# Output projection of the recurrent mixers in three fp32r products, with the recurrence's preparation reordered

### What does this kernel compute?

```python
def second_block(x, positions, ...):
    for l in range(DEPTH):                                    # DEPTH = 2
        x = x + 0.5 * swiglu(rmsnorm(x, ffn1_norm[l]), ...)
        h = rmsnorm(x, mix_norm[l])
        u = h @ w_in[l]
        ...
        y_conv = short_conv_mixer(c_x, c_b, c_c, conv_w[l])
        y_rwkv = rwkv7_mixer(rw_r, rw_k, rw_v, ...)
        y_ret = retention_mixer(rt_q, rt_k, rt_v, rt_g, positions, ret_gn_g[l])
        y_mla = mla_mixer(ml_qa, ml_kva, positions, ...)
        x = x + jnp.concatenate([y_conv, y_rwkv, y_ret, y_mla], axis=-1) @ w_out[l]
        x = x + 0.5 * swiglu(rmsnorm(x, ffn2_norm[l]), ...)
    return rmsnorm(x, final_norm)

def rwkv7_mixer(...):                                         # for each of two directions
    decay = jnp.exp(-jnp.exp(-jax.nn.softplus(-(w0 + jnp.tanh(wd) @ w2)) - 0.5))
    a = jax.nn.sigmoid(a0 + ad @ a2)
    k_dir = heads(k * (1.0 + (a - 1.0) * k_a))
    y = y + rwkv7_scan(rh, k_dir, vh, kk, heads(a), heads(decay), rev)
```

### What does the change do?

The outputs `oT` and the weights of the four units are split into high and low parts, and each product becomes three fp32r matmuls. The casts and subtractions are spread over the mixers: unit 0 while the last input products run, unit 1 in the retention part, unit 2's high part in the latent part, the rest after the solve's levels. High parts lie in buffers that are free at that time. In the recurrence's preparation the constant fills move into the latent part; the scale of the decay moves into the exponentials; `pr_kd`'s scaling moves from VectorE to ScalarE; the exponentials come ahead of the copies of `rw_g` and `rw_v`; `rw_ks` and `rw_PC` are made after `rw_prep`. The next feed-forward's first unit is split in halves inside the normalisation at the end instead of after it.

```diff
+        def act_mix_split(u, halves=(0, 1)):
+            nc.scalar.wait_ge(*mix_loaded(act_ring, u))
+            s = (act_ring.next + u) % SLOTS
+            for c in halves:
+                last = nc.scalar.copy(mix_hi(act_ring, u, c), ring[:, s, c * D:(c + 1) * D])
+            if 1 in halves:
+                last.then_inc(high_ready, 1)
+        def dve_mix_split(u, halves=(0, 1)):
+            nc.vector.wait_ge(high_ready, dve_ring.units + u + 1)
+            ...
+                last = nc.vector.tensor_tensor(ring_lo[:, s, cols], ring[:, s, cols],
+                                               mix_hi(dve_ring, u, c).bitcast(F32), ALU.subtract)
+        def act_mix_o(u, halves=slice(0, 2)):      # high part of oT
+            ...
+        def dve_mix_o(u, halves=slice(0, 2)):      # low part of oT
+            ...
+        def pe_mix_part(r, u, c, t, n, start, stop):
+            ...
+            return products(psum[:, 4 + 2 * t + n, :], mix_o_hi(r, u)[:, c, tok], oT_lo[:, 2 * u + c, tok],
+                            mix_hi(r, u, c)[:, at:at + 512], ring_lo[:, s, c * D + at:c * D + at + 512],
+                            start=start, stop=stop)
 # pe_rwkv
-            pe_project_some(slots, (0,), last_units=False)
-            pe.wait_ge(rw_sig, 2 * (l + 1))
+            pe_mix_unit(pe_ring, 0, first=True, final=False)
+            pe.wait_ge(rw_sig, 8 * (l + 1))
 ...
-            pe_project_some(slots, (1,), first=False)
+            pe_mix_unit(pe_ring, 1, first=False, final=True)
 ...
             def latent_rows(part):
-                return pe.matmul(psum[:, 4 + 2 * t + n, :], oT[:, 4 + c, t * P:(t + 1) * P],
-                                 ring[:, s_two, c * D + n * 512:c * D + (n + 1) * 512], start=(c == 0), stop=False)
+                return pe_mix_part(pe_ring, 2, c, t, n, start=(c == 0), stop=False)
 ...
-            pe_project_some(slots, (3,), first=False, ready=(rw_half, rw_done), value=l + 1, halves=2)
+            pe_mix_unit(pe_ring, 3, first=False, final=True, halves=2)
 # act_rwkv, after the eight sigmoids
+            act.preload_act_table(ACT.Exp)
+            act.drain()
+            for dp in range(4):
+                last = act.activation(pr_kd[:, dp, :], pr_a[:, dp, :], ACT.Identity, scale=col(l, V_KA + c),
+                                      bias=rw_om[:, c:c + 1])
+            last.then_inc(rw_made, 1)
+            act.wait_ge(rw_L, 2 * l + 1)
+            act.activation(pr_E1, pr_L, ACT.Exp, scale=-HALF).then_inc(rw_made, 1)
+            act.activation(pr_E2, pr_L, ACT.Exp, scale=HALF).then_inc(rw_made, 1)
+            act.wait_ge(rw_L, 2 * l + 2)
+            act.activation(pr_E3, pr_lw, ACT.Exp, scale=-HALF).then_inc(rw_made, 1)
             act.wait_ge(rw_gv, 2 * l + 1)
             act.copy(rw_g.rearrange("p c n -> p (c n)"), psum[:, 0, :])
             act.wait_ge(rw_gv, 2 * l + 2)
-            act.copy(rw_v.rearrange("p t n -> p (t n)"), psum[:, 2, :])
-            act.preload_act_table(ACT.Exp)
-            act.wait_ge(rw_L, l + 1)
-            act.activation(pr_E1, pr_L, ACT.Exp).then_inc(rw_exps, 1)
 ...
 # dve_rwkv, in the levels of the solve
+                if lv == 1:
+                    dve_mix_o(2)
+                if lv < 5:
+                    dve_mix_split(2 + (lv - 1) // 2, halves=((lv - 1) % 2,))
 ...
 # dve_rwkv, at the end
+                if c:
+                    dve_mix_o(3, slice(0, 1))
                 v.tensor_tensor(oT[:, 6 + c, :], rw_y[:, c, :], rw_g[:, c, :], ALU.mult)\
                  .then_inc((rw_half, rw_done)[c], 1)
+            dve_mix_o(3, slice(1, 2))
+            dve_next_half(l, 1)
```

More of the change, by code:

```diff
@@ L272, in build_kernel @@
         oT = place("oT", plan["oT"], [P, KC, SEQ])
+        oT_lo = place("oT_lo", plan["oT"], [P, KC, SEQ], F32R)
         ring = place("ring", plan["ring"], [P, SLOTS, UNIT])
@@ L2379, in build_kernel @@
         rw_act, rw_pre, rw_sig, rw_kraw = sem("rw_act"), sem("rw_pre"), sem("rw_sig"), sem("rw_kraw")
-        rw_L, rw_exps, rw_prep = sem("rw_L"), sem("rw_exps"), sem("rw_prep")
+        rw_L, rw_made, rw_prep = sem("rw_L"), sem("rw_made"), sem("rw_prep")
         rw_mats, rw_masked, rw_N, rw_T0 = sem("rw_mats"), sem("rw_masked"), sem("rw_N"), sem("rw_T0")
@@ L2496, in body @@
                         dve_split(m // 3 + 2, i)
+                    if n == 4 and m == 2:
+                        dve_mix_split(0)
             dve_row_scale(6)
@@ L2500, in dve_take_inputs, with mix_hi @@
             dve_conv(l)
+            dve_ring.take(U_CHUNKS // 3)
             body(0, 4, 24)
+        xT_lo_flat = xT_lo.rearrange("p k n -> p (k n)")
+        xT_top = xT_hi[:, 4:8, :].rearrange("p k n -> p (k n)")
+        SPARE = slice(2 * D, 3 * D)
+        def mix_hi(r, u, c):
+            slot = lambda j: (r.next + j) % SLOTS
+            if u == 0:
+                return ring_lo[:, slot(c), SPARE]
+            if u == 2:
+                return xT_top if c else ring_lo[:, slot(2), SPARE]
+            return xT_lo_flat[:, c * D:(c + 1) * D]
@@ new lines, in mix_o_hi, with mix_loaded @@
+        def mix_o_hi(r, u):
+            if u == 0:
+                return xTr_lo[:, 6:8, :]
+            at = 2 * D + (512 if u == 2 else 0)
+            return ring_lo[:, (r.next + 3) % SLOTS, at:at + 512].rearrange("p (c n) -> p c n", c=2)
+        def mix_loaded(r, u):
+            s = (r.next + u) % SLOTS
+            return ring_full[s], 16 * (r.count[s] + 1)
+        def act_mix_split(u, halves=(0, 1)):
[5 more added lines that the diff above has]
+                last.then_inc(high_ready, 1)
@@ new lines, in dve_mix_split @@
+        def dve_mix_split(u, halves=(0, 1)):
+            nc.vector.wait_ge(high_ready, dve_ring.units + u + 1)
+            s = (dve_ring.next + u) % SLOTS
+            for c in halves:
+                cols = slice(c * D, (c + 1) * D)
+                last = nc.vector.tensor_tensor(ring_lo[:, s, cols], ring[:, s, cols],
+                                               mix_hi(dve_ring, u, c).bitcast(F32), ALU.subtract)
+            if 1 in halves:
+                last.then_inc(low_ready, 1)
+        def act_mix_o(u, halves=slice(0, 2)):
+            n = halves.stop - halves.start
+            nc.scalar.copy(mix_o_hi(act_ring, u)[:, halves, :], oT[:, 2 * u + halves.start:2 * u + halves.stop, :])\
+              .then_inc(o_high, 1)
+            act_u.o += 1
@@ new lines, in dve_mix_o @@
+        def dve_mix_o(u, halves=slice(0, 2)):
+            dve_u.o += 1
+            nc.vector.wait_ge(o_high, dve_u.o)
+            k = slice(2 * u + halves.start, 2 * u + halves.stop)
+            nc.vector.tensor_tensor(oT_lo[:, k, :], oT[:, k, :], mix_o_hi(dve_ring, u)[:, halves, :].bitcast(F32),
+                                    ALU.subtract).then_inc(o_low, 1)
+        def pe_mix_part(r, u, c, t, n, start, stop):
+            s = (r.next + u) % SLOTS
+            tok, at = slice(t * P, (t + 1) * P), n * 512
+            return products(psum[:, 4 + 2 * t + n, :], mix_o_hi(r, u)[:, c, tok], oT_lo[:, 2 * u + c, tok],
+                            mix_hi(r, u, c)[:, at:at + 512], ring_lo[:, s, c * D + at:c * D + at + 512],
+                            start=start, stop=stop)
@@ new lines, in pe_mix_unit @@
+        def pe_mix_unit(r, u, first, final, halves=1):
+            pe = nc.tensor
+            s = (r.next + u) % SLOTS
+            pe.wait_ge(low_ready, r.units + u + 1)
+            for c in range(2):
+                if u == 3 or c == 0:
+                    pe.wait_ge(o_low, pe_u.o + u + c + 1)
+                for t in range(TILES):
+                    for n in range(2):
+                        last = pe_mix_part(r, u, c, t, n, start=first and c == 0, stop=final and c == 1)
+                        if final and c == 1 and (t, n) in ((0, 1), (0, 0), (1, 0))[:2 * halves - 1]:
+                            last.then_inc(acc_ready, 1)
+            last.then_inc(ring_free[s], 1)
@@ L2632, in dve_retention @@
                 last.then_inc(rt_decayed, 1)
+            dve_mix_o(0)
+            dve_mix_split(1)
         def dve_retention_out(l):
@@ L2666, in act_retention @@
             act.preload_act_table(ACT.Sqrt)
+            act_mix_split(1)
             act.wait_ge(ml_made, 3 * l + 1)
@@ L2728, in act_latent @@
             act.copy(ml_k[0:HD], psum[0:HD, 6:8, :].rearrange("p b (h n) -> p (b h) n", h=2)).then_inc(ml_copied, 1)
+            act_mix_split(2)
+            act.wait_ge(*mix_loaded(act_ring, 3))
             for h in range(MIX_HEADS):
@@ L2737, in act_latent @@
             act.copy(ml_v.rearrange("p t n -> p (t n)"), psum[:, 3, :]).then_inc(ml_copied, 1)
+            act.wait_ge(rt_done, l + 1)
+            act_mix_o(1)
             for h in range(MIX_HEADS):
@@ L2744, in dve_latent @@
             cos, sin = both(rope[RR, 2, :]), both(rope[RR, 3, :])
+            v.tensor_scalar(rw_om, col(l, V_KA, 2), -1.0, 1.0, ALU.mult, ALU.add)
             v.wait_ge(ml_kr_ready, l + 1)
@@ L2753, in dve_latent @@
```

(118 more changed lines are left out.)

### Where does the old version spend its time?

The page is one execution under the profiler, slowest core; times in us unless marked ns, Lnnn a source line. Parts: engine busy times, 40 slices in busy tenths (PEclk is TensorE's granted clock), DMA queues, the critical chain, the costliest instruction groups (busy, mean ns, idle before and its releaser), DMA issues.

```text
span 2041.4 us, 34461 instructions
## 1 busy us (share of the span) xinstructions
PE 1981.7 (97%) x14306; PEld 1688.6 (83%) x14316; DVE 1395.8 (68%) x1943; ACT 997.5 (49%) x1142; POOL 21.1 (1%) x36
## 2 busy tenths in 40 slices
PE   9999999999999999999999989999999999889998
PEld 7999987777896877788899686888888899677887
DVE  5455556788887679766755766777777755757776
ACT  4544446676675667644452514444544532415443
POOL 1000000000000000000000000000000000000000
PEclk9999999999999999999999999999999999999999
DMA  8545514789233679555554103555455543104553
GB/s 286 168 158 175 191 71 186 271 316 355 77 141 136 235 274 368 188 191 192 190 187 150 58 34 122 186 185 185 185 186 185 202 170 114 63 3 165 185 187 111
DMA packets 42071, 358.85 MB, mean 176 GB/s; under 512 B 4831, under 2 KB 4975, under 8 KB 8160
## 3 DMA queue, kind: packets, MB, share of 16 engines
q1 hardware_dynamic: 38720, 341.93, 45.3%
q0 software_dynamic: 3232, 15.19, 2.4%
HBM read 355.98 MB, written 1.12 MB: 175 GB/s over the span
## 4 chain that ended last, share of the span: by engine, by line
PE 81%; DVE 7%; ACT 5%; DMA 4%; DVEq 1%; issue 1%; SPq 0%; ACTq 0%
PE psum L942 15%; PE psum L480 15%; PE psum L481 14%; PE psum L482 14%; PE psum L944 8%; DMA ring<-moe_w 4%; PE psum L2871 3%; DVE ring_lo L1182 1%; ACT ring_hi L1177 1%; PE psum L866 1%; PE psum L1759 1%; ACT ring_hi L1208 1%; PE psum L1772 1%; PE psum L1787 1%; PE psum L3000 1%
## 5 line engine op out<-in xcount | busy, mean ns | idle before, releaser
L942 PE MATMUL psum<-xT_both,ring_hi 128*128 128x512 f32 x1344 | 478.6, 399 | 2.5 <-DVE xT_both L691 1.3
L494 DVE TENSOR_TENSOR ring_lo<-ring,ring_hi 128x3072 fp32r<-128x3072 f32 (+1 forms) x120 | 398.5, 3321 | 92.7 <-ACT ring_hi L488 92.4
L944 PE MATMUL psum<-xT_both,ring_lo 128*128 128x256 f32 x1344 | 377.1, 281 | 0.0
L488 ACT CAST ring_hi<-ring 128x3072 fp32r<-128x3072 f32 (+1 forms) x120 | 327.2, 2730 | 87.1 <-DMA ring<-mix_w 76.7
L942 PEld LDWEIGHTS psum<-xT_both,ring_hi 128*128 128x128 f32 x1344 | 252.5, 188 | 65.5 <-issue 3.3
L482 PE MATMUL psum<-xT_both,ring_lo 128*128 128x256 f32 x960 | 271.3, 283 | 0.0
L944 PEld LDWEIGHTS psum<-xT_both,ring_lo 128*128 128x128 f32 x1344 | 253.8, 189 | 2.8
L1182 DVE TENSOR_TENSOR ring_lo<-ring,ring_hi 128x2048 fp32r<-128x2048 f32 x86 | 196.0, 2289 | 41.9 <-ACT ring_hi L1177 41.5
L996 ACT COPY scratch<-psum 128x512 f32<-128x512 f32 x84 | 49.4, 588 | 292.1 <-PE psum L944 291.9
L482 PEld LDWEIGHTS psum<-xT_both,ring_lo 128*128 128x128 f32 x960 | 183.8, 191 | 0.0
L1177 ACT CAST ring_hi<-ring 128x2048 fp32r<-128x2048 f32 x86 | 163.8, 1914 | 20.4 <-DMA ring<-moe_w 20.2
(11 more groups left out here) (473 smaller groups left out, 3707.4 us busy)
## 6 DMA issues: line engine op xcount, KB each, us to landing
ring<-ff_w SPq DMA_DIRECT2D x88, 1536.0 KB, 6.5
ring<-moe_w SPq DMA_DIRECT2D x94, 1024.0 KB, 6.8
ring<-mix_w SPq DMA_DIRECT2D x20, 1536.0 KB, 6.6
ring<-dil_qk SPq DMA_DIRECT2D x23, 1024.0 KB, 4.9
ring<-proj_w SPq DMA_DIRECT2D x16, 1024.0 KB, 4.9
ring<-dil_v SPq DMA_DIRECT2D x8, 1536.0 KB, 6.6
ring<-sb_w SPq DMA_DIRECT2D x8, 1536.0 KB, 7.1
scratch<-rel_dram POOLq DMA_DIRECT2D x16, 384.0 KB, 4.4
```

The costliest lines, as they stand in the source:

```text
L488: nc.scalar.copy(ring_hi[:, s, 0:floats], ring[:, s, 0:floats]).then_inc(high_ready, 1)
L494: nc.vector.tensor_tensor(ring_lo[:, s, 0:floats], ring[:, s, 0:floats], ring_hi[:, s, 0:floats].bitcast(F32), ALU.subtract).then_inc(low_ ...
L942: nc.tensor.matmul(psum[:, bank, :].rearrange("p (w n) -> p w n", w=2), ring_hi[:, s, cols], xT_both[:, :, k, :], start=(k == 0), stop=False)
L944: last = nc.tensor.matmul(psum[:, bank, 0:SEQ], ring_lo[:, s, cols], xT_hi[:, k, :], start=False, stop=(k == KC - 1))
```

### How long did it take before?

| what | value |
|---|---|
| median of 3 runs | 2044.18 us (2041.52 to 2045.73) |
| span of the profiled execution | 2041.4 us |
| TensorE busy (PE) | 1981.7 us, 97% |
| VectorE busy (DVE) | 1395.8 us, 68% |
| ScalarE busy (ACT) | 997.5 us, 49% |
| plain fp32 matmuls of units 0, 1 and 3, L866 | 96 records, 592 ns median |
| one output-projection stretch of the first layer | 1160.7 to 1251.8 us |

### Faster or slower?

Faster: a run takes 0.54% less time than it did.

The changed kernel takes 2031.77 us (median of 5 runs, 2031.42 to 2034.05); the kernel before took 2041.52 us beside it (5 runs). The ratio is 0.9946, 95% interval 0.9934 to 0.9958, which is 11.0 us of 2041.52 (the two medians lie 9.75 us apart). The predicted time was 2032 us, with 13 us of gain in its sum.

A forecast was written before the change was run, and what follows sets the result against it. TensorE, with a chain through ScalarE and VectorE, was taken to set the pace at both places. 3.0 + 3.9 - 0.5 = 6.4 us a layer, about 13 us off 2044.2, gave 2031, taken as 2032 us, range 2027 to 2039.

The forecast's parts named there:

- A unit of the output projection: Output projection: eight full fp32 matmuls taking 7.06 us become three fp32r matmuls each, 5.5 us, 1.5 us less.
- The tail: End of each layer: units 2 and 3 get faster, about 3.0 us less a layer, if split outputs come in time.
- The preparation: Recurrence's preparation: earlier exponentials' table load and faster units 0 and 1 bring prepared matmuls forward, 3.9 us less a layer.
- ScalarE's scalings: Recurrence's preparation: four scalings move to ScalarE behind the table load, some 0.38 us each.
- VectorE's products behind them: Recurrence's preparation: VectorE's products take 7.9 us and end near 1173.7, with TensorE arriving near 1173.4.
- The 0.5 us to be given back by delayed copies: Behind the preparation: copies delayed by the new order give back about 0.5 us a layer.
- Splits hide: Recurrence's levels and earlier: splits fit into VectorE's waits, each 2.51 us in the levels, so they count for nothing.
- The strongest danger named: Whole kernel: unhidden splits add 12 us a layer on VectorE, making it 11 us slower, 2055 us; slower had chance 0.05.

### Why was the prediction right, and where steps of it were not?

**The main cause.** The change makes the kernel 11.0 us faster (ratio 0.9946). The time comes from two places in each of the two layers, where TensorE's output-projection units race with steps of ScalarE and VectorE: the preparation of the recurrence became 3.46 us shorter and the tail of the layer 2.43 us, 11.8 us over both layers. The two halves of the change meet differently there. In the preparation they add: with the three fp32r products alone it became 1.68 us shorter, with the reordering alone (plain fp32 matmuls kept) 1.65 us, with both 3.46. In the tail neither is worth much without the other: 0.60 us with the products alone, 0.0 with the moved cast of the next feed-forward's first unit alone, 2.43 with both.

In the time of the whole kernel the products alone gave nothing, 2044.29 us against 2043.37 before (ratio 1.0007, interval 0.9997 to 1.0016), because, by its profiled execution, the 2.3 us a layer that they saved at the two places were lost in other stretches, in part at a lower granted clock of TensorE (0.91 against 0.95 ahead of the preparation of the first layer). The reordering and the moved casts alone, with plain matmuls, gave 2039.91 us (0.9987): 1.65 us a layer in the preparation, nothing in the tail, and 1.1 and 1.25 us behind the preparation, where the clock was higher than before.

**A unit of the output projection, eight matmuls of 512 columns, was to cost 1.5 us less.** The prediction took 0.88 us for a plain fp32 matmul of 512 columns and three times 0.23 us for its replacement. The 13 matmuls that run without a wait at the end of a layer took 11.36 us before, 0.874 us each, and 9.1 us after, 0.70 us each: 1.4 us for a unit. The step held, at a little less than its size. The Trainium skill, page "FP8 and Floating Point Precision", section "TensorE Precision Notes", says that true fp32 takes four passes through the array. The trace comes near that: 0.874 us against 0.23 us for one fp32r matmul, a ratio of 3.8.

**The tail: 3.0 us a layer predicted, 2.43 measured (18.23 to 15.80 us).** This step, two units of eight matmuls at the full saving, was mis-sized, and its reason was incomplete. Two of the 16 matmuls, the latent products that stand ahead of the head sums of the squares, gain nothing, as TensorE then waits for the squares: from the end of the first sums (1235.87 before, 1233.03 after) to the end of the next ones took 2.51 us before and 2.49 after. The other 14 gain 0.17 us each, 2.4 together. And the step was put as if unit 3 alone ended the chain, "if the split outputs come in time". The runs show a second condition, to which the prediction gave no term: with the next feed-forward's first unit cast in its old place, VectorE's whole subtraction (3.36 us) ends behind the fast unit 3, and the tail takes 17.63 us.

**The preparation: 3.9 us a layer predicted ahead of the prepared matmuls, 3.46 measured (18.84 to 15.38 us).** The mechanism was right: the exponentials' table load waited behind unit 0, and with it moved TensorE and VectorE arrive 0.9 us apart. With the exponentials in their old place and fast products it took 17.16 us, as unit 0 ahead of the table load is shorter by then; with the new place and plain products 17.19 us, as TensorE arrives last. The term that was too small is ScalarE's scalings, taken at 0.38 us each by the sigmoids' rows: the four took 2.08 us, 0.52 us each, 0.56 us more than taken. VectorE's products behind them took 7.7 us (1166.72 to 1174.42), where 7.9 was taken. The scalings carry a scale and a bias per partition where the sigmoid carries a bias, and they read another buffer; which of the two makes the 0.14 us of difference the runs do not show. The Trainium skill, page "ScalarE: Activation LUTs", section "What ACT_TABLE_LOAD costs", gives about 93 ns for each such operand, less than the 0.14 us measured here.

**The 0.5 us to be given back by delayed copies.** From the first prepared matmul to the first level the first layer lost 0.37 us, close to it, but the second layer gained 1.11 us. Most of this is TensorE's clock, for which the prediction had no term: the same 64 records of matmuls took 3.37 and 3.55 us in the two layers before, and 3.36 and 1.98 us after. Before the change the mean granted clock there was 0.68 and 0.70 in the two layers; after it, 0.73 and 1.00. What the delayed work cost is seen in TensorE's wait ahead of these 64 records, which grew from 0.99 to 1.14 us.

**Splits hide: counted as nothing.** In the levels and chunk steps this is shown, 46.05 us before and 46.04 after with 5.0 us more VectorE work, although a premise was misread: of VectorE's ten waits in the levels only three are 2.51 or 2.52 us long, not each, and one is 1.58. The four half subtractions lie in these four. In the retention and latent parts, ahead of the preparation, it was not quite so: 35.85 us became 36.37 and 36.21, a loss of 0.5 and 0.35 us that the sum left out. How much of that is the splits stays open, as kernels with the same splits took 35.91 to 36.79 us there at the same mean granted clock (0.95).

**The sum.** 13 us was forecast; the stretches give 5.0 and 6.7 us, 11.7 together, and the timed ratio 11.0 (interval 8.6 to 13.5). The two places gave 11.8 us where 13.8 was forecast, and the rest cost 0.1 us where 1.0 was forecast; there 1.2 us of losses met 1.1 us that the clock gave in one layer. So errors cancelled, and that the measured time lies 0.2 us from the forecast is luck: it owes something to the kernel before too, whose median was 2044.18 us in the first three runs and 2041.52 over five. The strongest danger named, splits that do not hide, did not come about; VectorE's added work was 9.5 us a layer, where 12 was taken.

### What carries over to other kernels?

When a step on the busiest engine is made cheaper, look at who would arrive last then: read at that place when the other engines are done, and move their work in the same change, or the faster step only waits. Here the faster products alone were worth 0.60 us of 2.43 at the end of a layer, and the moved cast alone nothing. Look also at what stands behind the step in the other engines' order: in the preparation the faster unit shortened the other chain as well, and each half of the change kept its 1.7 us. Work put into the waits of a long chain of small steps was free here, as each piece fitted into the wait it was given (1.21 us into 2.52). Where plain fp32 matmuls sit on the path, split operands and three fp32r products took 0.70 us instead of 0.874 us for 512 columns, at a price of 1.21 us of VectorE for each 1,024 columns of weight.

### What did the runs show of the hardware?

The clock granted to TensorE was worth nearly as much as a step of the change. The view by windows, behind the first prepared matmul of each layer, of the changed kernel (us, busy time and instructions by engine, granted clock, DMA share, GB/s):

```profile
1174.60:1180.00 5.40, 4.26 (x128) 3.80 (x124) 5.40 (x11) 0.00 (x0) 0.00 (x0) 0.73 0.80 294
...
1762.70:1767.30 4.60, 3.14 (x128) 2.76 (x128) 4.49 (x10) 0.00 (x0) 0.00 (x0) 1.00 0.90 334
```

The matmuls that this is about, in the timeline of the second layer (the first layer's 3.36 us stand further up):

```profile
1765.07 1.98 PE L2947 MATMUL psum<-scratch 64*64 64x128 f32 x64 [1.14 <-DVE scratch L3256]
```

The same place in the first layer of the kernel with plain products and the rest of the change (the second layer has 1.00 too):

```profile
1175.70:1180.10 4.40, 3.19 (x130) 2.80 (x129) 3.58 (x5) 0.00 (x0) 0.00 (x0) 1.00 0.74 237
```

And of the one with fast products and the old place of the exponentials (second layer 0.51):

```profile
1177.00:1183.50 6.50, 5.57 (x128) 5.09 (x128) 5.87 (x11) 0.00 (x0) 0.00 (x0) 0.50 0.44 186
```

With plain products TensorE came to this point without a wait and kept the higher level (2.4 GHz, 1.00); the stretch to the first level took 9.98 us. After a wait of 2.70 us it ran at the lower level (1.2 GHz, 0.50) through this window, and the stretch took 12.21 us; with the next unit's cast also undone the same wait gave 0.71 and 0.52 in the two layers. After 0.9 us of wait the changed kernel had a part of the stretch at the lower level in its first layer (0.73) and none in its second (1.00), with the same waits of 0.9 and 1.14 us in both. So the plain, slower products had a small gain of their own behind the preparation, 1.1 and 1.25 us in the two layers against the kernel before (which waited 1.58 us and had 0.68 and 0.70), and the changed kernel shows a difference of 1.3 us between its layers that is no work of the change. What decides it between two equal waits these runs do not show.
